# Modulation rows through a DRAM scratch, a norm by tiles and quarters, and expert choice moved up

## The diff under test

Four rows of 2048 (two gates, the scale with the norm's weight, the shift) are written by GpSimd from their column form `modt` and `sc_ffn` to a scratch `mod_rows` in DRAM once they are made, and later read back with a broadcast over the partitions into `gb1`, `gb2`, `sc_row` and `sh_row`; the TensorE spreads and their ScalarE evictions go. The loop of the second output projection is unrolled, and the squares of `X` are summed tile by tile, block 0 on VectorE behind each gated tile and block 1 on ScalarE, into `ss_part`. Behind the projection the norm's scale is made from the sums, and `XN2` is scaled, turned and split by quarters of 512 columns: the query projection starts with quarters 0 and 1, and 2 and 3 follow between its chunks. `early()` now works at stated chunks, begins the choice of experts two chunks earlier, covers all four groups of block 0, and is cut off with the last chunk of the query projection; what is left of it goes on between the rows of the first table, where before the second group was finished ahead of them. The file's helper `clock(now)` counts chunks: `until(n)` yields until chunk n is reached.

```diff
@@ -275,6 +275,7 @@
         sc_ffn = tiny("sc_ffn", [KT])
         ada_sum = tiny("ada_sum", [len(ADA_STEP)])
         lam_t = [tiny(f"lam_t{i}", [LB]) for i in range(5)]
+        ss_part = tiny("ss_part", [NB, OUT_TILES])
         p_col = tiny("p_col", [LB])
         n_col = tiny("n_col", [LB])
...
@@ -461,6 +461,7 @@
         def hdim(x):
             return x[:, :].unsqueeze(2)
 
+        mod_rows = nc.dram_tensor("mod_rows", [4, D], F32, kind="Internal").ap()
         block = ctx.enter_context(nc.Block())
 
 
@@ -538,8 +539,22 @@
             pool.wait_ge(sem("ada_dots"), ADA_DOTS)
             pool.dma_start(ctx_x[:, :, :], a["ctx"].rearrange("o (b p) d -> p (o b) d", p=P)).then_inc(
                 sem("ctx_landed"), 16)
+            for r, source in enumerate((modt[:, 2 * KT:3 * KT, 0], modt[:, 5 * KT:6 * KT, 0], sc_ffn[:, :],
+                                        modt[:, 3 * KT:4 * KT, 0])):
+                if r == 0:
+                    pool.wait_ge(sem("mod_done"), 1)
+                pool.dma_start(mod_rows[r, :].rearrange("(k p) -> p k", p=P), source,
+                               allow_slow_non_contiguous=True).then_inc(sem("rows_stored"), 16)
             pool.wait_ge(sem("ctx_done"), 1)
             pool.dma_start(sgu_n[:, :], a["sgu_n"].partition_broadcast(P)).then_inc(sem("ctx_landed"), 16)
+            pool.wait_ge(sem("rows_stored"), 16 * 4)
+            pool.wait_ge(sem("h_ready"), NB * 2 * MH)
+            for r, made in enumerate((gb1, gb2)):
+                pool.dma_start(made[:, :], mod_rows[r, :].partition_broadcast(P)).then_inc(sem("rows_loaded"), 16)
+            pool.wait_ge(sem("rows_loaded"), 16 * 2)
+            pool.wait_ge(sem("y2_ready"), KT)
+            for r, made in enumerate((sc_row, sh_row)):
+                pool.dma_start(made[:, :], mod_rows[2 + r, :].partition_broadcast(P)).then_inc(sem("rows_loaded"), 16)
 
             for p, (table, b) in enumerate((("u_tab", 0), ("v_tab", 0), ("u_tab", 1), ("v_tab", 1))):
...
@@ -1010,36 +1011,26 @@
             pe.wait_ge(sem("ml_y_ready"), 1)
             turn(lambda j, m: P2[:, m % 2, O_K + (2 * j + m // 2) * P:O_K + (2 * j + m // 2 + 1) * P], DB, "ml_turned")
 
-            def spread(column):
-                for j in range(4):
-                    for m in range(4):
-                        mm = pe.matmul(DB[j][:, m * P:(m + 1) * P], column(4 * j + m).to_broadcast([P, P]), ident[:, :],
-                                       start=True, stop=True)
-                    mm.then_inc(sem("spread_ps"), 1)
-
             pe.wait_ge(sem("y2_ready"), KT)
-            spread(lambda k: modt[:, 2 * KT + k, 0:1])
-            pe.wait_ge(sem("spread_ready"), 4)
-            spread(lambda k: modt[:, 5 * KT + k, 0:1])
-            linear(S_OUT2, Q_OUT2, OUT_TILES)
-
-
-            pe.wait_ge(sem("spread_ready"), 8)
-            norm_turned(5, 4, XN2)
-            u_ready(4)
-            spread(lambda k: sc_ffn[:, k:k + 1])
-            pe.wait_ge(sem("spread_ready"), 12)
-            spread(lambda k: modt[:, 3 * KT + k, 0:1])
+            linear_among(S_OUT2, Q_OUT2, 0, OUT_TILES, iter(()))
+
+            def queries_turned(r):
+                pe.wait_ge(sem("xn_ready"), NB * xn_made[5] + r + 1)
+                if r >= 2:
+                    pe.wait_ge(sem("u_ready"), KT * 4 + CK * (r - 1))
+                turn_part(r, XN2, DB[2 * (r % 2):2 * (r % 2) + 2])
 
             def queries():
-
-                pe.wait_ge(sem("spread_ready"), 16)
-                yield from pause(5)
+                until = clock(0)
+                for r in range(2, CPT):
+                    queries_turned(r)
+                    yield from until(r - 1)
                 for t in range(OUT_TILES):
+                    yield from until(CPT * (t + 1))
                     pe.wait_ge(acc_free_act, Q_WQ + t + 3)
                     pe.wait_ge(acc_free_dve, Q_WQ + t + 3)
                     turn(lambda j, m: q_tok[:, t % 2, m % 2, (2 * j + m // 2) * P:(2 * j + m // 2 + 1) * P], DB[0:2], "pq_turned")
-                    yield from pause(2)
+                    yield from until(CPT * (t + 1) + 1)
                     pe.wait_ge(sem("q_t_ready"), 2 * (t + 1))
                     if t:
                         pe.wait_ge(sem("key_s_ready"), 2 * t)
@@ -1048,9 +1039,10 @@
                             mm = pe.matmul(DB[2 + b][:, hp * NKEY:(hp + 1) * NKEY], q_t[:, t % 2, hp, span(b)],
                                            keys[:, hp % 2, :], start=True, stop=True)
                         mm.then_inc(sem("key_ps"), 1)
-                    yield from pause(2)
-
-            linear_among(S_WQ, Q_WQ, 0, OUT_TILES, queries())
+
+            queries_turned(0)
+            queries_turned(1)
+            linear_among(S_WQ, Q_WQ, 0, OUT_TILES, queries(), ready=u_parts(4, 1))
 
             for b in range(NB):
...
@@ -1518,18 +1487,25 @@
                     act.activation(UH[:, 4 + b, :], DB[j][:, m * T:(m + 1) * T], ACT.Copy, scale=col("mlnorm", b)).then_inc(
                         sem("yh2_ready"), 1)
 
-            def spread(q, dst):
-                for j in range(4):
-                    act.wait_ge(sem("spread_ps"), 4 * q + j + 1)
-                    act.activation(dst[:, j * CW:(j + 1) * CW], DB[j][:, :], ACT.Copy).then_inc(sem("spread_ready"), 1)
-
-            spread(0, gb1)
-            spread(1, gb2)
-            linear(S_OUT2, Q_OUT2, OUT_TILES, nothing)
-            norm_turned(5, 4, lambda k: sc_ffn[:, k:k + 1], lambda k: modt[:, 3 * KT + k, 0:1])
-            act.wait_ge(sem("u_ready"), KT * 5)
-            spread(2, sc_row)
-            spread(3, sh_row)
+            def squares():
+                until = clock(0)
+                for t in range(OUT_TILES):
+                    yield from until(CPT * (t + 1) + 2)
+                    w = slice(t * CW, (t + 1) * CW)
+                    act.wait_ge(acc_free_dve, Q_OUT2 + t + 3)
+                    act.activation(XN2[:, 1, w], X[:, 1, w], ACT.Square, accum_out=ss_part[:, 1, t:t + 1]).then_inc(
+                        sem("ss_ready"), 1)
+
+            linear_among(S_OUT2, Q_OUT2, 0, OUT_TILES, nothing, squares())
+            act.wait_ge(sem("ms_ready"), 6)
+            act.activation(rms[:, :], ms[:, :], ACT.Sqrt).then_inc(sem("rms_ready"), 1)
+
+            def queries_part(r):
+                turned_part(r, 4, DB[2 * (r % 2):2 * (r % 2) + 2], lambda k: sc_ffn[:, k:k + 1], lambda k: modt[:, 3 * KT + k, 0:1],
+                            S_WQ)
+
+            queries_part(0)
+            queries_part(1)
 
             def to_q(par, t):
                 if t >= 2:
@@ -1537,19 +1513,22 @@
                 act.activation(q_tok[:, t % 2, 0, :], ACC[par][0][:, :], ACT.Copy).then_inc(acc_free_act, 1)
 
             def queries():
-                yield from pause(6)
+                until = clock(0)
+                for r in range(2, CPT):
+                    queries_part(r)
+                    yield from until(r - 1)
                 for t in range(OUT_TILES):
+                    yield from until(CPT * (t + 1) + 1)
                     for j in range(2):
                         act.wait_ge(sem("pq_turned"), 2 * t + j + 1)
                         act.activation(q_t[:, t % 2, 2 * j:2 * j + 2, :], DB[j][:, :].rearrange("p (b t) -> p b t", t=T),
                                        ACT.Copy).then_inc(sem("q_t_ready"), 1)
-                    yield from pause(2)
+                    yield from until(CPT * (t + 1) + 2)
                     for b in range(NB):
                         act.wait_ge(sem("key_ps"), NB * t + b + 1)
                         act.activation(key_s[b][:, 2 * GH * t:2 * GH * (t + 1), :],
                                        DB[2 + b][:, :].rearrange("p (b t) -> p b t", t=NKEY), ACT.Copy).then_inc(
                             sem("key_s_ready"), 1)
-                    yield from pause(2)
 
             linear_among(S_WQ, Q_WQ, 0, OUT_TILES, to_q, queries())
...
@@ -1985,6 +1941,7 @@
                                                   ALU.mult))
                 link(dve.scalar_tensor_tensor(sc_ffn[:, :], modt[:, 4 * KT:5 * KT, 0], 1.0, col("nffn", 0, KT), ALU.add,
                                               ALU.mult))
+                dve.sem_inc(sem("mod_done"), 1)
                 yield
 
             step(FF_STEP, S_END, tile=FT - 1, plan=ADA_END, chunk0=C_END, dots0=D_END, work=ctx_rows())
...
@@ -2300,11 +2257,30 @@
                     x = X[:, b, bass.ds(t * CW, CW)]
                     ins = dve.scalar_tensor_tensor(x, x, x_rms[:, b:b + 1], g_tmp[:, b, :], ALU.mult, ALU.add)
                 ins.then_inc(acc_free_dve, 1)
-
-            dve.wait_ge(sem("spread_ready"), 8)
-            linear(S_OUT2, Q_OUT2, OUT_TILES, add_gated)
-            dve.wait_ge(acc_free_dve, Q_WQ + 2)
-            norm_turned(5, 4, lambda k: sc_ffn[:, k:k + 1], lambda k: modt[:, 3 * KT + k, 0:1])
+                dve.wait_ge(acc_free_dve, Q_OUT2 + t + 3)
```

(56 more changed lines are left out.)

## The program it belongs to

```python
s1, b1, g1, s2, b2, g2 = ...                      # the six modulation rows: shift, scale, gate, shift, scale, gate
h = x + g1 * (y @ w_out_2)                        # second output projection, 2048 x 2048
u = rmsnorm_2(h, norm_ffn) * (1 + b2) + s2        # modulated
q = (u @ wq).reshape(n, 8, 2, 128)                # query projection, 2048 x 2048
s = jnp.einsum('nhpc,pkc->nhpk', q, keys)         # 128 keys for each half
s1, i1 = top_k(s[:, :, 0], 16); s2, i2 = top_k(s[:, :, 1], 16)
sc, ci = top_k((s1[..., :, None] + s2[..., None, :]).reshape(n, 8, 256), 16)
e = 128 * i1[ci // 16] + i2[ci % 16]              # 128 experts of each token
w = softmax(sc) * gelu(einsum('nd,nhkd->nhk', u, u_tab[e]))
out = rmsnorm_2(h + g2 * einsum('nhk,nhkd->nd', w, v_tab[e]), norm_final)
```

## The kernel as it stood

| what | value |
|---|---|
| median of 3 runs | 3156.72 us (3150.7 to 3161.92) |
| profiled execution, its own time | 3152.1 us |
| its span | 3150.3 us |
| mean granted TensorE clock | 0.834 of full speed |
| TensorE products busy | 2142.5 us (68%) |
| VectorE busy | 2502.2 us (79%) |
| ScalarE busy | 838.5 us (27%) |
| GpSimd busy | 545.3 us (17%) |
| gathers of `u_tab` and `v_tab` | 256 each, 21.5 and 25.5 us from issue to landing |

### Profiler output for the unedited kernel

The page is one execution under the profiler, slowest core; times in us unless marked ns, Lnnn a source line. Parts: engine busy times, 40 slices in busy tenths (PEclk is TensorE's granted clock), DMA queues, the critical chain, the costliest instruction groups (busy, mean ns, idle before and its releaser), DMA issues.

```text
span 3150.3 us, 24953 instructions
## 1 busy us (share of the span) xinstructions
PE 2142.5 (68%) x8704; PEld 1610.3 (51%) x8704; DVE 2502.2 (79%) x2665; ACT 838.5 (27%) x863; POOL 545.3 (17%) x626
## 2 busy tenths in 40 slices
PE   8999999999999999999877920002655300015654
PEld 7888878888888877888666820001212100002221
DVE  6666679999999877556555689999998799987776
ACT  5544443333333376345243410000000000000000
POOL 0000000000000000000000033443333343333331
PEclk9999999999999999999988965555687655558676
DMA  6454768898889944445123489999999999999996
GB/s 238 174 192 181 297 248 328 339 343 337 321 321 340 346 164 163 151 161 187 67 94 120 161 365 343 417 422 422 421 422 421 422 422 422 422 421 422 422 422 252
DMA packets 132484, 955.32 MB, mean 303 GB/s; under 512 B 14704, under 2 KB 14960, under 8 KB 16688
## 3 DMA queue, kind: packets, MB, share of 16 engines
q0 software_dynamic: 89120, 646.75, 50.5%
q1 hardware_dynamic: 43136, 306.44, 26.5%
q10 hardware_dynamic: 144, 1.05, 0.1%
HBM read 952.08 MB, written 2.10 MB: 303 GB/s over the span
## 4 chain that ended last, share of the span: by engine, by line
PE 57%; DMA 24%; DVE 16%; issue 2%; ACT 1%; POOL 0%; POOLq 0%; SPq 0%; DVEq 0%; ACTq 0%
DMA rows_g<-in_v_tab_dram,idx 17%; PE bank L572 16%; PE bank L576 16%; PE bank L573 16%; DVE rows_g L2404 11%; DMA rows_g<-in_u_tab_dram,idx 7%; PE bank L1063 4%; DMA raw<-in_wstream_dram 1%; PE bank L869 1%; PE bank L1016 1%; PE bank L611 1%; PE bank L999 0%; DVE WL L1605 0%; PE bank L818 0%; PE bank L623 0%
## 5 line engine op out<-in xcount | busy, mean ns | idle before, releaser
L1063 PE MATMUL bank<-rows_g,diag 128*128 128x512 f32 x512 | 376.0, 903 | 922.3 <-DVE bank L2427 665.0
L1605 DVE TENSOR_TENSOR WL<-raw,WH 128x2048 fp32r<-128x2048 f32 x288 | 659.1, 2290 | 319.8 <-ACT WH L1077 313.4
L572 PE MATMUL bank<-WH,UH 128*128 128x512 f32 x1952 | 769.2, 394 | 4.1 <-DVE WL L1605 4.1
L576 PE MATMUL bank<-WH,UL 128*128 128x512 f32 x1952 | 761.9, 390 | 0.0
L573 PE MATMUL bank<-WL,UH 128*128 128x512 f32 x1952 | 761.5, 390 | 0.0
L1077 ACT ACTIVATE WH<-raw 128x2048 fp32r<-128x2048 f32 x288 | 551.6, 1917 | 699.8 <-DMA raw<-in_wstream_dram 682.0
L1063 PEld LDWEIGHTS bank<-rows_g,diag 128*128 128x128 f32 x512 | 144.3, 296 | 1153.0 <-DVE bank L2427 666.0
L2404 DVE CUSTOM_DVE_ANT_0 rows_g<-rows_g,bank 128x2048 f32<-128x2048 f32 x256 | 574.2, 2285 | 19.4 <-DMA rows_g<-in_u_tab_dram,idx 18.6
L2427 DVE SCALAR_TENSOR_TENSOR bank<-rows_g,gate_w,bank 128x2048 f32<-128x2048 f32 x190 | 447.5, 2355 | 122.1 <-DMA rows_g<-in_v_tab_dram,idx 103.3
L572 PEld LDWEIGHTS bank<-WH,UH 128*128 128x128 f32 x1952 | 367.8, 188 | 80.6 <-issue 3.6
L576 PEld LDWEIGHTS bank<-WH,UL 128*128 128x128 f32 x1952 | 367.4, 188 | 77.2
(11 more groups left out here) (360 smaller groups left out, 1423.7 us busy)
## 6 DMA issues: line engine op xcount, KB each, us to landing
raw<-in_wstream_dram SPq DMA_DIRECT2D x288, 1024.0 KB, 4.8
ada_w<-in_ada_dram POOLq DMA_DIRECT2D x96, 1024.0 KB, 7.0
rows_g<-in_u_tab_dram,idx POOLq DMA_INDIRECT x256, 21.5
rows_g<-in_v_tab_dram,idx POOLq DMA_INDIRECT x256, 25.5
X<-in_x_dram SPq DMA_DIRECT2D x4, 512.0 KB, 9.7
c_row<-in_c_rows_dram POOLq DMA_DIRECT2D x1, 2048.0 KB, 9.8
ctx_x<-in_ctx_dram POOLq DMA_DIRECT2D x1, 2048.0 KB, 10.9
out_dram<-X SPq DMA_DIRECT2D x2, 1024.0 KB, 6.4
```

The lines of the kernel that those rows point to most:

```text
L572: pe.matmul(o, ah[:, k0 + k, t], wh[:, w], start=first and k == 0, stop=False)
L576: mm = pe.matmul(o, al[:, k0 + k, t], wh[:, w], start=False, stop=last and k == nk - 1)
L1063: mm = pe.matmul(bank[c], diag[:, n % 2, :], row(q)[:, c * CW:(c + 1) * CW], start=s == SHARE - 1, stop=s == SLOTS - 1)
L1605: dve.tensor_tensor(WL[:, n % SLOTS_W, :], raw[:, n % SLOTS_W, :], WH[:, n % SLOTS_W, :].bitcast(F32), ALU.subtract).then_inc(lo_ready, 1)
```

## A guess before measuring

The prediction took TensorE as the chain of waits where the change acts. About 8 us net at the front plus 22 in the gap, less 2 among query products, gave about 28 us: 3129 us, between 3115 and 3147.

## Measured

New time over old: 0.9978, so close to no change.

| | before | after |
|---|---|---|
| median, us | 3155.81 (20 runs, 3150.7 to 3163.72) | 3148.14 (20 runs, 3142.9 to 3154.87) |
| ratio to before | | 0.9978, 95% interval 0.9969 to 0.9986 |
| profiled execution, span, us | 3150.3 | 3152.1 |
| VectorE busy, us | 2502.2 | 2495.5 |
| TensorE products busy, us | 2142.5 | 2133.0 |

The change made the kernel faster by 7.7 us (0.22%), where 28 us were forecast. The profiled executions are single ones out of a spread of about 12 us; they serve to place the time, and the medians to size it.

The account below looks back on a forecast made before the run.

Parts of the forecast that it names:

- the front: Before the second output projection, two spreads and two evictions, 1601.4 to about 1611.4 us: about 10 us go, 2 given back.
- a slower clock: At the second output projection: an estimated 2 us given back because, without the spreads, nothing warms TensorE's clock.
- the gap between the two projections: Second output projection's last product to query projection's first: 35.3 us becomes 11 plus 2 to 3, saving about 22 us.
- 2 given back among the query products: In the query projection: two quarters turned among the products cost about 2 us.
- a delay of the weight stream by the stores: Slower case: 8,192 four-byte elements stored to DRAM delay the weight stream; then about 3172 us. Chance of slower 0.06.
- another cause: Slower case: VectorE's extra choice steps starve the query projection; then about 3172 us. Chance of slower 0.06.
- the band within 0.3%: Whole kernel: time within 0.3% of before, chance 0.09; faster by over 0.3% had 0.85, slower 0.06.
- slow first products: At the start of the query projection: 2 to 3 us, beside the 11 us estimated to stay in the gap.
- the last query eviction: End of the query projection, at 1827.5 us before: comes 28 us earlier.
- The start of the rows: First table: moved choice work and waiting for key scores give a few us either way; gathers move whole with it.

## Afterwards

### Why the prediction was wrong, and where it was right

The change made the kernel 7.7 us faster (3155.81 to 3148.14 us, ratio 0.9978, interval 0.9969 to 0.9986). The main cause of so small a gain: it brings some 28 us behind the mixers and loses 21 to 25 us by the medians (18 to 27 by the ratios) about 500 us earlier, where four modulation rows are stored to DRAM as single 4-byte elements. With these stores moved to a stretch in which no weight chunk is awaited the kernel took 3127.0 us; with the stores left out, 3127.5; with the stores alone added to the kernel before, 3180.2 against 3155.6.

- The forecast was 3129 us, between 3115 and 3147: 8 us off the front (10 for the spreads, less 2 for a slower clock), 22 out of the gap between the two projections, 2 given back among the query products. The step that failed is the term that it left out of the sum: it put the stores at nothing, without a reason. They cost 21 us in the change (3148.1 less 3127.0) and 24.6 in the kernel before. The time fell just outside the range.

- It had named a delay of the weight stream by the stores, beside another cause, as a way to a slower end at 3172 us. The mechanism was the right one, and its size was off: 3172 would have meant some 43 us on top of the forecast, about twice what the stores cost. At their real cost the kernel still ends faster, but by 0.22%, in the band within 0.3% that had been given a chance of 0.09. The kernel was slower than forecast for the reason named, without being slower than before.

- How the delay works: in 1096 to 1138 us a packet of the weight queue took 1.44 us instead of 0.31, three 1 MB chunks in a row landed after 30.4 to 38.3 us where the median is 4.8, and TensorE stood still for 25.6 us. Only two chunks are prepared ahead, and TensorE needs about 5.5 us for a chunk (87 us for sixteen): no reserve for a chunk that is 25 us late. The dense stages are a chain of such chunks, so the shift goes through to the end.

- What makes a store harmful was narrowed by two runs. With the sixteen elements of a partition written side by side in DRAM, but three of four rows still read from every second element in SBUF, the time stayed at 3152.7 us. With both sides side by side it was 3127.3. The Trainium skill, in "DMA: Bandwidth & Descriptors", section "Queues, rings and completion order", says that a DMA engine takes turns between its queues by whole packets, of at most 64 descriptors. The same page of the Trainium skill says in its section "Why a DMA increments its semaphore by 16 and not by 1" that one descriptor moves one contiguous run of the last dimension. By these two a row of 2048 single elements makes at least 32 packets, an estimate, and the trace agrees: 32 packets of 256 bytes for a row. That the turns between packets are what stretches a packet of the weight queue from 0.31 to 1.44 us fits this, but no run here shows it: what happens inside the engines stays open.

- The gap between the projections was right. It was put at 11 us and 2 to 3 for slow first products, and it shrank from 35.3 to 11.6 us. With the stores late TensorE was busy for only 6.1 of the 14 us from 1688 to 1702, and the mean granted clock there was 0.63 of full speed. In the changed kernel the first twelve query products begin 0.43 us apart and later ones 0.23, which costs 12 times 0.2, or 2.4 us; the granted clock is at its lower level there.

- The front was right: with the stores late the output projection begins at 1599.3 instead of about 1611.4 us. 10 of these 12 us were forecast. The rest is luck: at 1140 us this execution already ran 2.3 us ahead of the traced one before. The projection itself took 89.0 us instead of 87.3, close to the 2 us put down for a slower clock; its first nine products begin about 0.43 us apart.

- The query projection was undersized: with the stores late it went from about 93.5 us to 99.9. The slow start accounts for 2.4 us of it and leaves 4, where 2 were put down for two quarters turned among its products. Still the last query eviction came 27.7 us earlier, against 28 forecast: the 2 us too little here and the 2 us of luck at the front cancel.

- The start of the rows was better than forecast, and a part was given back: in the trace with the stores late the first row is used 34 us earlier, the last row of that table for the second token block 30.5 us earlier (2773.8 against 2804.3), and the end comes 31.9 us earlier. The medians, of other executions, lie 28.6 us apart. More choice steps stand among the rows than before. Doing three of them ahead of the first row took 3.6 us off the changed kernel, with overlapping intervals, so how much of this is due to them isn't settled.

### What to carry to other kernels

Here moving a few KB by DMA cost by its runs, not by its bytes: ask of every rearranged copy how many separate runs both sides have, and what else is on the DMA engines when it goes out. If a weight stream with a short lead is running then, make both sides contiguous or move the copy to a stretch without stream; here either gave back the whole 21 us. The contiguous stores were tried with rows in another order, so a kernel that uses them needs its rows made in that order. When a wait grows, divide a queue's share by its packets: here the queue that was busier and moved less was the one held up.

### What the runs showed of the hardware

Four stores of 8 KB, issued by GpSimd within 6.2 us, took 14.6 to 36.2 us to land beside the weight stream in the kernel before, and up to 32.3 us in a stretch almost without other traffic; as runs of sixteen on both sides stores of the same size landed after 4.8 to 7.0 us, the read-backs included in these figures. For the late stores their queue's share of the engines was only 8.0% over the 40 us of the view, while they took up to 32.3 us to land: the time of single elements hardly showed as busy share of their own queue.
